# One decoder layer on eight cores: the attention without barriers around it, its operands loaded in order of first use, w_in loaded two blocks ahead, and the norm of the own rows taken once

## What was changed

1. **Barriers.** The two around the attention are gone, with the resets of PE's record of the banks. What they covered is waited for singly: the buffers that an operand overlays, the landings of each operand, and PSUM banks by `PS.take` as elsewhere. The first load of w_out, `pool_wo(e, 0)`, moves from ahead of the attention to head 5, and the others wait for the last matmul of the attention.
2. **Operands of the attention.** The queries and the mask are split into head 0 and the rest, the values of a pair of heads by dilation, each with a semaphore of its own; `sp_before_attention` issues them in another order.
3. **w_in.** `pool_w` issues up to two loads beyond the one in use, where it was one. There are still three buffers, so load i waits for the last use of load i - 3 as before.
4. **Own norm.** Norm 4 has its `nx` steps on DVE only and no `nc`. SP stores the row `rB[0]` of norm 0 to a scratch tensor `rscr` in HBM and loads it back, spread to 128 partitions, before group 3. The column of norm 0 is kept (`rcol[4]` is `rcol[0]`).
5. **End of the attention.** The weight of the norm goes into POOL's write of `AT` (a copy becomes a tensor_scalar multiply); the multiplication by 1/rms is shared, DVE the even and POOL the odd rows. PE starts w_out with the first eight of 16 matmuls for all three parts of output block 0, and waits for each row of the other eight singly (`pe_wo`).

The diff, cut to its core:

```diff
@@ norm_steps
+    if n == 4:
+        return [("nx", n, kc) for kc in range(16)] + [("nr", n)]
...
+    rcol = [rcol[0], rcol[1], A0.alloc("rcol2", [128, 8], F32), rcol[1], rcol[0]]
...
-    BAR = ["gla", "att", "end"]
+    BAR = ["end"]
@@ pe_norm_step, act_norm_step
+        if n == 4:
+            return
@@ pe_scores
-        e.wait_ge(*S["d_aq"].at())
+        e.wait_ge(*S["d_aq1" if h else "d_aq0"].at())
@@ pe_values
-        e.wait_ge(*S[f"d_vg{h // 2 % 2}"].at(h // 2))
+        e.wait_ge(*S[f"d_vg{'abc'[b['di']]}{h // 2 % 2}"].at(h // 2))
@@
+    def pe_wo(e, dc, p, w, a0):
+        c0, n = PARTS_OWN[p]
+        if a0 == 0:
+            PS.take(e, ("wo", dc, p), S["x1"].at(dc, p))
+            e.wait_ge(*S[f"d_wo{dc // 2 % 4}"].at(dc // 2))
+            e.wait_ge(*S["AT"].at(3, 1))
+        for ac in range(a0, a0 + 8):
+            if ac >= 8:
+                e.wait_ge(*S[("ATd", "ATp")[ac % 2]].at(ac - 8))
+            ins = e.o.matmul(PS.f32("wo", dc, p)[:, 0:n], lhsT=w[:, ac, dc % 2 * 128:dc % 2 * 128 + 128], rhs=AT[:, ac, c0:c0 + n], start=ac == 0, stop=ac == 15)
...
@@ pe_wout
+                if dc == 0:
+                    for p in range(3):
+                        pe_wo(e, dc, p, w, 0)
+                for p in range(3):
+                    if dc:
+                        pe_wo(e, dc, p, w, 0)
+                    pe_wo(e, dc, p, w, 8)
@@ tensor_program (the other engines alike)
-        barrier(e, "gla")
-        PS.emptied = [None] * 8
         pe_attn(e)
-        barrier(e, "att")
-        PS.emptied = [None] * 8
@@
-    def dve_attn_finish(e):
+    def attn_finish(e, odd):
         e.wait_ge(*S["fr"].at())
-        for h in range(8):
+        for h in range(odd, 8, 2):
             e.wait_ge(*S["ATa"].at(h))
...
+            e.o.tensor_mul(out=AT[:, 8 + h, 0:1024], in0=AT[:, 8 + h, 0:1024], in1=ssatt[:, 0:1024]).then_inc(*S[("ATd", "ATp")[odd]].hit(h))
@@ pool_w
-        while issued[0] <= min(WINDEX[load] + 1, len(WPLAN) - 1):
+        while issued[0] <= min(WINDEX[load] + 2, len(WPLAN) - 1):
@@ pool_att
-        e.o.tensor_copy(out=AT[:, 8 + h, 0:1024], in_=attf[:]).then_inc(*S["ATa"].hit(h))
+        e.o.tensor_scalar_mul(out=AT[:, 8 + h, 0:1024], in0=attf[:], scalar1=nw[:, NW_ATT + h:NW_ATT + h + 1]).then_inc(*S["ATa"].hit(h))
@@ pool_attn
+            if (h, i) == (5, 1):
+                for j in range(2):
+                    e.wait_ge(*S[f"d_so{j}"].at(3, 2 + j))
+                pool_wo(e, 0)
@@ pool_wout
+        e.wait_ge(*S["full"].at("aO", 7, NB - 1))
         for cb in range(1, 4):
             pool_wo(e, cb)
@@ sp_front
+            elif kind == "nr":
+                if st[1] == 4:
+                    e.wait_ge(*S["gk"].at(1, 3, 1))
+                    e.wait_ge(*S["kvst"].at(1, 3, 1, 1))
+                    e.wait_ge(*S["full"].at("rc", 2))
+                    e.o.dma_start(out=rB[0][:], in_=rscr.broadcast_to([128, NTOK])).then_inc(*S["d_rs"].hit(1))
+            elif kind == "nc":
+                if st[1] == 1:
+                    e.o.dma_start(out=rscr, in_=rB[0][0:1, :]).then_inc(*S["d_rs"].hit(0))
@@ sp_before_attention
...
         sp_keys(e, 0)
+        e.o.dma_start(out=aqT[:, 0, :], in_=qscr[0]).then_inc(*S["d_aq0"].hit())
+        e.o.dma_start(out=sm[:, 0, :], in_=am[:, 0, :]).then_inc(*S["d_am0"].hit())
+        sp_values(e, 0, (0,))
+        e.o.dma_start(out=valid[:], in_=valid_d).then_inc(*S["d_val"].hit())
+        sp_values(e, 0, (1,))
+        e.o.dma_start(out=aqT[:, 1:8, :], in_=qscr[1:8].rearrange("h p n -> p h n")).then_inc(*S["d_aq1"].hit())
         sp_keys(e, 1)
+        sp_values(e, 0, (2,))
+        e.o.dma_start(out=sm[:, 1:8, :], in_=am[:, 1:8, :]).then_inc(*S["d_am1"].hit())
@@ sp_values
+        if p == 1:
+            e.wait_ge(*S["AT"].at(3, 1))
```

91 lines of the change are left out of this document (39 added, 52 removed).

## The computation

```python
h = rmsnorm(x, attn_norm_w)                 # x * rsqrt(mean(x^2) + eps) * w
proj = h @ w_in                             # -> gq, gk, gv, gg, glr (GLA); aq, ak, av (attention)
log_a = log_sigmoid(glr @ w_gk_up + b_gk) / 16
o, S = gla_chunked(gq, gk, gv, log_a, s0)   # S_t = diag(a_t) S_{t-1} + k_t^T v_t, o_t = q_t S_t
for dil in (1, 4, 16):                      # query t attends to t - j*dil, j = 0..128
    o_d, lse_d = strided_window_attention(aq, ak, av, dil, slopes)
att = combine_dilations(outs, lses)         # softmax over the three lse
gla_part = rmsnorm(gla_o, gla_norm_w) * silu(gg)
att_part = rmsnorm(att, att_out_norm_w)     # over all 1024 columns
x = x + concat([gla_part, att_part]) @ w_out
x = x + square(relu(rmsnorm(x, ffn_norm_w) @ w_up)) @ w_down
y = rmsnorm(x, final_norm_w)
```

## The kernel as it stood

| | us |
|---|---|
| median of 3 runs | 2584.21 (2584.16 to 2757.3) |
| the profiled execution | 2570.92 |
| its span, slowest core (core 0) | 2569.4 |
| spans of the eight cores | 2543.7 to 2569.4 |

### One profiled run, no edit

One profiled execution on the slowest core, in us unless ns is written; L12 is line 12 of the kernel. 1 busy time (PEld: TensorE's weight loads), 2 busy tenths in 40 slices (PEclk: granted clock), 3 DMA queues, 4 the chain that ended last, 5 costly groups with the idle time before them and its releaser, 6 DMA issues.

```text
span 2569.4 us, 44545 instructions; the slowest of 8 cores (2543.7 to 2569.4 us)
## 1 busy us (share of the span) xinstructions
PE 2309.6 (90%) x16898; PEld 1615.9 (63%) x16898; DVE 816.5 (32%) x1428; ACT 621.1 (24%) x1221; POOL 371.7 (14%) x521
## 2 busy tenths in 40 slices
PE   3988988988988999889558869999999999999998
PEld 1876556666665667666346646666666666666666
DVE  1222234343433441222223332232423333242326
ACT  3222033222222231444424411201010100101014
POOL 0001012121212220122233325200000000000000
PEclk9999998999999999989778789999999999999999
DMA  7677554678867854223454146545162432516213
GB/s 194 151 194 173 114 119 108 133 157 164 158 128 165 168 112 88 48 56 63 125 121 118 42 87 152 106 84 99 34 120 55 90 71 62 99 34 115 53 47 134
DMA packets 115121, 278.64 MB, mean 108 GB/s; under 512 B 12217, under 2 KB 61369, under 8 KB 103890
## 3 DMA queue, kind: packets, MB, share of 16 engines
q0 software_dynamic: 36800, 161.76, 35.6%
q1 hardware_dynamic: 78114, 114.03, 14.5%
HBM read 403.12 MB, written 34.37 MB: 170 GB/s over the span
## 4 chain that ended last, share of the span: by engine, by line
PE 78%; DMA 12%; ACT 2%; issue 2%; DVE 2%; SPq 1%; POOL 1%; DVEq 1%; POOLq 0%; ACTq 0%
PE ps L791 18%; PE ps L815 17%; PE ps L512 15%; PE ps L500 13%; DMA wblk_n<-wflat 5%; PE ps L775 4%; DMA v_own<-kout_k 2%; PE ps L704 2%; DMA k_own<-kout_k 2%; PE ps L722 2%; PE ps L583 1%; PE ps L735 1%; PE ps L576 1%; PE ps L460 1%; DMA xres_o<-xT 1%
## 5 line engine op out<-in xcount | busy, mean ns | idle before, releaser
L512 PE MATMUL ps<-wblk_n,hb_n 128*128 128x256 bf16 (+1 forms) x4288 | 508.2, 278 | 59.5 <-DMA wblk_n<-wflat 47.2
L512 PEld LDWEIGHTS ps<-wblk_n,hb_n 128*128 128x128 bf16 (+1 forms) x4288 | 421.6, 99 | 127.7 <-issue 64.8
L815 PE MATMUL ps<-HT_m,wd_m 128*128 128x348 bf16 (+3 forms) x3072 | 453.8, 310 | 0.3 <-ACT HT_m L1141 0.3
L791 PE MATMUL ps<-hb_n,wu_m 128*128 128x348 bf16 (+1 forms) x3072 | 452.7, 310 | 0.0
L500 PE MATMUL ps<-hb_n,wblk_n 128*128 128x512 bf16 (+4 forms) x2192 | 421.3, 351 | 20.3 <-DMA wblk_n<-wflat 19.7
L791 PEld LDWEIGHTS ps<-hb_n,wu_m 128*128 128x128 bf16 x3072 | 300.2, 98 | 151.3 <-issue 0.2
L815 PEld LDWEIGHTS ps<-HT_m,wd_m 128*128 128x128 bf16 x3072 | 300.1, 98 | 151.5 <-issue 0.8
L500 PEld LDWEIGHTS ps<-hb_n,wblk_n 128*128 128x128 bf16 (+1 forms) x2192 | 214.7, 100 | 203.8 <-issue 36.0
L1141 ACT ACTIVATE HT_m<-rl_m 128x348 bf16<-128x348 f32 (+1 forms) x192 | 94.4, 492 | 751.5 <-DVE rl_m L1458 751.5
L1478 DVE TENSOR_TENSOR x1T_o<-x1T_o,ps 128x348 f32<-128x348 f32 (+3 forms) x384 | 196.1, 515 | 238.4 <-PE ps L815 238.4
L1458 DVE SCALAR_TENSOR_TENSOR rl_m<-ps,rB_n 128x348 f32<-128x348 f32 (+1 forms) x192 | 99.7, 519 | 353.8 <-PE ps L791 353.8
(11 more groups left out here) (188 smaller groups left out, 1821.3 us busy)
## 6 DMA issues: line engine op xcount, KB each, us to landing
wblk_n<-wflat POOLq DMA_DIRECT2D x52, 1024.0 KB, 12.0
xc_n<-xT SPq DMA_DIRECT2D x80, 512.0 KB, 6.5
wu_m<-wu_flat POOLq DMA_DIRECT2D x16, 2048.0 KB, 13.4
wd_m<-w_down POOLq DMA_DIRECT2D x16, 2048.0 KB, 24.4
Kt_s<-ck POOLq DMA_DIRECT2D x32, 256.0 KB, 6.8
Vt_s<-cv POOLq DMA_DIRECT2D x32, 256.0 KB, 6.1
xres_o<-xT SPq DMA_DIRECT2D x16, 512.0 KB, 6.3
y_own<-ytok_f SPq DMA_DIRECT2D x8, 1024.0 KB, 4.0
```

The source lines that it names most:

```text
L512: ins = e.o.matmul(ps[0:m, 0:ncols], lhsT=hb[n % 2][:, kc, t0:t0 + m], rhs=wv[:, kc, 0:ncols], start=kc == 0, stop=kc == 15)
L791: ins = e.o.matmul(ps[:, 0:n], lhsT=ub[:, kc, fc * 128:(fc + 1) * 128], rhs=hT[:, kc, c0:c0 + n], start=kc == 0, stop=kc == 15)
L815: ins = e.o.matmul(ps[:, 0:n], lhsT=wd[g % 2][:, fc, dc * 128:(dc + 1) * 128], rhs=HT[g % 2][:, fc, c0:c0 + n], start=f8 == 0, stop=f8 == 7)
```

## Measured

The kernel now needs 3.6% less time.

The changed kernel took 0.964 of the time of the kernel before (95% interval 0.959 to 0.969), that is 2491 us for 2584 (two comparable executions of five against four of five). On another chip the ratio was 0.967 (0.965 to 0.968). The forecast was 2486 us, a ratio of 0.962. The profiled execution took 2492.6 us where the prediction's sum gives 2472, so the terms of the sum were 20 us too good; that the final number still came out near is luck, as is shown at the end. Where the 20 us are is the subject of what follows.

A forecast was written before the change was run, and what follows sets the result against it. PE, busy 90% of the span, was taken as the bound, so only its idle time counts. Terms -65 - 17 + 7 - 10.5 - 11 - 2 = -98.5 us took the median from 2584.2 to 2486 us, range 2463 to 2514.

The forecast's parts named there:

- w_in two ahead, waits: PE's 66.9 us of waits for w_in go but for 2 us at two places: -65 us, bounds -67 and -55.
- The clock: PE's 36.8 us of half-clock work after waits runs at full clock: -17 us, bounds -9 and -18.4.
- The start: A third w_in block issued at the start delays the constants, and all that follows: +7 us, between 0 and +7.4.
- The own norm: PE loses matmuls of lines 460 and 482 in group 2's stage: -10.5 us, between 9.9 and 11.6.
- First barrier: Ahead of the attention, POOL's first mask comes earlier, limited by its write of `AT`: -11 us, bounds -8 and -15.7.
- Finish: At the second barrier, products shared by DVE and POOL let PE finish block 0 earlier: -2 us, bounds 0 and -6.4.
- w_out's blocks: The next block of w_out, issued 2 us later behind POOL's products and needed 10 us after, holds: no cost.
- `pool_att`, the split operands: In the attention, POOL's added multiply is hidden if at most 3.4 us late, and split operands land early: 0.
- the low clock: Rival: w_in's waits go but other short gaps keep PE's clock low: 2503 us, chance 0.10.
- the start was not free: Rival judged: nothing in the way at start and barrier, constants slip ahead, finish at its best: 2470 us, chance 0.11.
- the DMA engines at 0.87: Rival: DMA engines bound group 1's stage at share 0.86, landings take 20 us or more: 2527 us, chance 0.08.
- The slower case: Rival: POOL's wait for w_in holds `Kt` loads and starves the sample units: 2630 us, chance 0.03.

The follow-up runs named there:

- Experiment 1: The kernel before with one edit, w_in issued two blocks ahead in place of one: 2504.3 us, ratio 0.973.
- experiment 3: The changed kernel with the own norm (norm 4) computed a second time, as in the kernel before: 2497.4 us, ratio 0.970.
- experiment 4: The changed kernel with the two barriers around the attention put back: 2498.3 us, ratio 0.971.
- experiment 11: The changed kernel itself, unchanged, measured again on another chip: 2487.5 us, ratio 0.967 to the kernel before.
- experiment 5: The changed kernel with w_in's third load held until the last constant has landed: two comparable executions of 2486.3 and 2492.9 us.
- experiment 6: The changed kernel with constants ahead of x; w_in's first block waits for them, second and third for the sixth and twelfth square: 2487.2 us, ratio 0.962.
- experiment 7: The changed kernel with constants first, w_in's second and third blocks held back further, the small samples' x moved into the middle of x: 2472.2 us, ratio 0.961.
- experiment 9: The changed kernel with all eight products of the finish on VectorE and w_up's first block issued six blocks later: 2486.9 us, ratio 0.962.

## Afterwards

### Why the prediction was right, and where it wasn't

The points in its own order; the measured sizes are medians over the cores.

- *w_in two ahead, waits: -65.* Measured -54 in the median (59.7 to 5.8), -53 alone, and -60 on core 0 (66.9 to 6.5). The place of the one wait left and its cause were forecast; 6.5 us stayed there on core 0, not 2. The other part of the miss is the core: the 66.9 us to start from were those of core 0, and the eight cores waited 55 to 71.
- *The clock: -17.* Measured -14: right in kind. The half-clock stretches behind waits went, those at the ends of groups stayed. Experiment 1 has this term by itself. The attention runs at half clock in stretches too, and those the term left out (see the first barrier).
- *The start: +7.* Measured +7.8 at the first product in this execution, +5.2 to +5.9 in experiments 1, 3, 4 and 11; ACT's first row came 6.7 us later, as worked out. The mechanism was half right. The constants do land behind the third block, and the Trainium skill's rule of turns between queues (DMA: Bandwidth & Descriptors, Queues, rings and completion order) fits that. But experiments 5 and 6 took the constants out of the way and gained 1.3 and 0.5 us, and experiment 7, with the blocks held back too, 12.4: by these the bytes among x, and not the constants, put the first product back.
- *The own norm: -10.5.* Measured -10.0 and -11.4 (experiment 3). Right. The row from `rscr` cost nothing that shows.
- *First barrier: -11.* Measured -11.8 for border and attention together. The first score was rightly passed over: experiment 3 shows why the bound of -15.7 could not be reached. In the median the way there was as forecast: the third `Sout` came 13.8 us behind the end of the front against 13.2 before ("I expect them to land as before"), PE's wait was 14.9 us for "some 14", and GpSimd's first mask came 22.2 us behind the end of the front against 31.8, 9.6 us earlier and not 11, as GpSimd's writing of `AT` took 5.5 us, not 5.0, beside VectorE's masks. On core 0 the third `Sout` came at 16.1 us, the writing took 6.74, and the mask gained 6.6. Of the gain, 8.8 us are there when head 1 begins; the other 3 come in later heads and were in no term. They go with the clock: a head takes 23.8 us at a granted clock of 0.79 and 22.1 at 0.89, and which heads run at which differs by core and by execution. So it is in part luck that -11 was met. The fourth of eight heads on core 0, before and then changed (us, busy of PE, PEld, DVE, ACT, POOL, the granted clock, DMA share, GB/s):

```profile
1368.17:1391.97 23.80, 20.60 (x185) 16.44 (x184) 7.73 (x11) 10.02 (x17) 8.33 (x7) 0.78 0.09 35
```

```profile
1288.10:1310.23 22.13, 18.88 (x184) 15.34 (x184) 7.84 (x11) 9.91 (x16) 10.59 (x8) 0.89 0.12 39
```

  Of the time before, 9 us were the barrier's own, GpSimd's drain (experiment 4).
- *Finish: -2.* Measured -1.2. The last product was forecast 12.0 us behind VectorE's first and came after 12.4. The lock was told of in the prediction but not drawn to its end: by it the split could only lose against VectorE alone, and it lost 2.7 us (experiment 9).
- *w_out's blocks: "that holds", 0.* Measured +2.5, up to +6 on single cores; in experiment 11 the same kernel shows +0.1 in the median and up to +8 on one core, so the size isn't settled. The blocks of w_out held; the residual's chunks came late (20.4 us at the longest, 20.0 before), and PE waited 3.3 us behind one of them. They shared the engines with w_out's blocks, issued 12.9 us ahead of their first use where it was 15.8, and with 2 MB of w_up, issued at the same place as before. This transfer was in no term.
- *`pool_att`, the split operands: 0.* GpSimd's copy with the multiply takes 2.84 us, under the 3.4 allowed, and no wait for it shows.

Against the measured terms the sum of -98.5 has 11 us too much in the waits, 3 in the clock, 1 each at the start and in the finish and 2.5 in w_out, and 1 too little at the border. The measured terms add up to -81; the median spans differ by 77, the slowest cores by 78, and the 3 to 4 us between are within what stages differ by from execution to execution. The rest of the forecast, that the time stands 13.3 us above the profiled execution in both kernels, was wrong too: the changed kernel's comparable executions took 2489.4 and 2492.6 us, the profiled one being the latter, while the kernel before had been profiled at 2570.9, below all of its five timed executions (2580.4 and more). The two errors, 20 and 15 us, go in opposite ways, and by that luck 2486 came out near 2491. On the chip of experiment 11 the two kernels differ by 84 us, and 98.5 is 14 too much.

Of the rivals, the low clock didn't stay, the start was not free, and the DMA engines at 0.87 (forecast 0.86) are not the bound: w_in's median landing is 11.9 us, against 12.0 before. The slower case came true in small: VectorE, which never waited for `Kt` before, now does, 0.6 to 7.2 us in all on a core, 2.3 in the median. The prediction had named that as a sign of being wrong; the stages of groups 0 to 2, in which these loads stand, got shorter all the same.

### What to carry to other kernels

A wait read on one core is one sample: w_in's waits were 55 to 71 us over the eight cores. Take the median of the cores before it enters a sum, for the kernel before and for the one after. When loads are issued earlier, ask at each place which bytes now pass ahead of the ones that are needed first; ordering the bytes by first use gave 12 us at the start and, ahead of the attention, 13 by the start of its second head. Splitting products of two SBUF operands between VectorE and GpSimd lost 2.7 us here against VectorE alone.

### What the runs showed of the hardware

- VectorE and GpSimd, each with a product of two bf16 tensors of 128 x 1024 in SBUF: 1.22 and 2.13 us alone, 3.11 us each side by side. Three masks of VectorE take 6.77 us beside GpSimd's products and masks, where three singly would take 2.07 (0.69 each).
- A barrier of five engines cost 0.3 to 0.5 us after the last one at the border to w_out, and 9.1 to 9.2 us at the border to the attention, in two kernels alike; there GpSimd's drain took 11.7 and 12.5 us, 8.7 of it after its last product had ended.
- The fourth head of the attention in the kernel before took 23.8 us at a granted clock of 0.78 on core 0 and 22.1 at 0.89 on core 7, in one execution.
- SyncE's queue stood 9.45 us at one load of values in 512-byte pieces, with eleven loads issued in the 12.4 us before it, and so did all that was queued behind.
